# One stage for the head normalisation and the output projection of an RWKV-7 layer

## The chip, the core and the metric

The kernel runs on one core of one Trainium2 chip. The metric is the device time of one execution in microseconds. A core has TensorE (PE in the rows, with its weight loads as PEld), VectorE (DVE), ScalarE (ACT), GpSimd (POOL) and SyncE (SP), which issues most of the DMAs here; the engines run their own instruction streams and meet at semaphores.

## The reference, cut to what matters

The kernel computes two decoder layers for 1024 prompt tokens and 32 sample tokens (8 sequences of 4), 1056 tokens of width 1024, all in float32. Layer 0 is attention, layer 1 is RWKV-7 time mixing, and a gated convolutional feed-forward network (FFN) follows each. The change is in the end of the time mixing, behind the recurrence, which gives `y` (16 heads of 64):

```python
mu = jnp.mean(y, axis=-1, keepdims=True)
var = jnp.mean(jnp.square(y - mu), axis=-1, keepdims=True)
yn = ((y - mu) * lax.rsqrt(var + RK_GN_EPS)).reshape(Bt, T, D) * ln_w + ln_b
bonus = jnp.sum(rf * kh * r_k, axis=-1, keepdims=True) * vf
out = ((yn + bonus.reshape(Bt, T, D)) * g) @ w_o
...
xp = xp + rms_norm(out, norm_mix_post[i])
hp = rms_norm(xp, norm_ffn_pre[i])
```

`rf`, `kh`, `vf` and `g` come from projections that earlier stages left in DRAM.

## The kernel before

Activations lie as [128 partitions, 8 blocks of features, 1056 tokens]; a block k holds two heads. The stages around the change run one after the other, each with a barrier at its end.

**stage_rwkv_out** (tiles named `gn_`, printed below) works block by block over all 1056 tokens, in three banks of 352. SP loads the new rows of y, then `r`, `kf`, `v`, `g` of two blocks at a time, then the first 128 columns of `w_o`. First pass: PE multiplies block k of y by a centring matrix (L4093), ACT squares and copies the result (L4116, L4117), DVE makes r·r_k·kf (L4133), and PE adds both up by head (L3169, three banks at three groups of columns of the array). When all eight blocks are through, ACT takes one square root, DVE one reciprocal (L4136). Second pass: PE spreads the 16 rows over the 128 partitions of block k (L3177), and DVE scales (L4141), weighs v with the bonus (L4148), shifts (L4153) and gates (L4160 for the prompt, L4162 for the samples). The result goes to the tile `receptance`.

**stage_out** (tiles `ro_`, L1994) is shared with the attention layer. It takes chunks of 352, 352, 208 and 144 tokens, and in each chunk 8 units of 8 products (output block n, a sum over 8 input blocks) into a ring of four PSUM banks. Of each unit, ACT takes the square (L2134) and the copy (L2135), and DVE adds the square to a tally (L2159). The post-norm of a chunk runs under the products of the next one, in fixed places of each engine's program:

```python
if c >= 1 and n == 0:
    sums(c - 1)
if c >= 1 and n == 6:
    sums_new(c - 1)
```

These are PE's. ACT does `root` at n 1, `squares_new` at n 4 and `root_new` at n 7. DVE does `renew` at n 2 (a reciprocal L2164, eight multiplications L2168, two additions of the old x L2179), `fold` at n 5 (L2188) and `norm` at n 7 (a reciprocal L2192, eight multiplications L2196). Behind the last chunk the same steps run alone. At n 4 of the first chunk PE also turns the convolution taps and states of the FFN (L1947, L1949). The next stage is the up-projection of the FFN (`fup_`, L2297).

## Time and profile before

| what | value |
|---|---|
| median of 3 runs | 4816.67 us (4815.05 to 4820.21) |
| the profiled execution | 4815.52 us, its span 4813.9 us |
| PE busy over the span | 4233.9 us, 88% |
| DVE busy, ACT busy | 2855.3 us (59%), 1137.2 us (24%) |
| head normalisation, its first DMA issue to the first product | 3685.84 to 3764.80 |
| output projection, first product to the end of the last | 3764.80 to 3899.2 |
| post-norm of the last chunk, to the last DVE instruction | 3899.2 to 3916.2 |
| first product of the FFN | 3917.96 |

Times inside the span count from its start. A row of a timeline gives the start, the length from the first start to the last end of a merged group, the engine, the line, the operation and the number of instructions, and in square brackets the idle time before it and who ended it. One float32 matmul of the program is two records of PE, so a unit of 8 products is x16. One window row gives, behind its bounds and length, the busy time of PE, PEld, DVE, ACT and POOL with counts, then the granted TensorE clock as a share of its 2.4 GHz level (0.50 is 1.2 GHz), the busy share of the DMA engines, and GB/s.

### The profile page before, as it was taken

The page shows a single profiled execution, that of the slowest core. Times are in us where ns is not written, and L with a number is a line of the kernel's source. Part 1 is how long each engine was busy: PE and PEld are TensorE (multiplying, and loading weights), DVE is VectorE, ACT ScalarE, POOL GpSimd, SP SyncE. Part 2 cuts the span into 40 slices and gives each one's busy share as a digit, 9 for nine tenths or more (in the row PEclk, how much of TensorE's full clock was granted, in tenths as well). Part 3 has the DMA queues.
Part 4 walks back from the last instruction along what each step waited for, and adds up shares of the span by engine and source line. Part 5 has one row for each costly group of instructions (what it writes and reads, how often), then busy time and mean ns, then how long its engine had stood idle before and what let it go on. Part 6 is the DMA issues. An engine that isn't in the chain of part 4 may idle for free. (4 is left out here: it accounts for less than half of the span.)

```text
span 4813.9 us, 83200 instructions
## 1 busy us (share of the span) xinstructions
PE 4233.9 (88%) x33121; PEld 3228.6 (67%) x33150; DVE 2855.3 (59%) x4132; ACT 1137.2 (24%) x2177; POOL 315.1 (7%) x443
## 2 busy tenths in 40 slices
PE   8998889877767989999998999778887889999998
PEld 5565335444434778887997755477875578888897
DVE  3799665379951365556456122479986465656454
ACT  1200455344432212221101012222222122222100
POOL 0000000310035000000000000022220000000000
PEclk9999999899977999999999999899998899999999
DMA  3011000289985211111443122422214311111443
GB/s 104 22 35 52 18 1 1 51 302 363 355 255 159 87 56 44 40 38 50 130 132 102 69 100 77 164 62 56 65 38 159 83 59 35 44 44 35 114 137 115
DMA packets 558769, 463.43 MB, mean 96 GB/s; under 512 B 77553, under 2 KB 476441, under 8 KB 555274
## 3 DMA queue, kind: packets, MB, share of 16 engines
q1 hardware_dynamic: 527410, 409.31, 27.2%
q10 hardware_dynamic: 21312, 32.85, 2.0%
q0 software_dynamic: 9728, 16.80, 1.2%
q8 instruction: 226, 3.70, 0.3%
q14 instruction: 93, 0.76, 0.0%
HBM read 397.01 MB, written 61.71 MB: 95 GB/s over the span
## 5 line engine op out<-in xcount | busy, mean ns | idle before, releaser
L346 PE MATMUL proj_acc<-hT,oT 128*128 128x352 f32 x864 | 258.7, 463 | 6.2 <-SPq L320 6.2
L346 PEld LDWEIGHTS proj_acc<-hT,oT 128*128 128x128 f32 x864 | 165.6, 192 | 99.6 <-SPq L320 7.1
L2343 ACT ACTIVATE fup_c<-fup_c 128x1072 f32<-128x1072 f32 x44 | 48.3, 1097 | 503.2 <-DVEq L2391 503.2
L550 DVE TENSOR_SCALAR_CACHE_REDUCE oT<-scores,proj_cand 128x384 bf16<-128x384 f32 (+1 forms) x186 | 164.4, 943 | 1.1
L3519 POOL TENSOR_TENSOR scan_om<-scan_low,scan_level 128x512 f32<-128x512 f32 x80 | 130.8, 1646 | 394.1 <-PE scan_u L3601 297.3
L1261 DVE MAX8 sstick_best<-vtok 32x8 f32<-32x4100 f32 x32 | 141.1, 4409 | 0.0
L1264 DVE MATCH_REPLACE8 vtok<-sstick_best,vtok 32x4100 f32<-32x4100 f32 x32 | 140.8, 4401 | 0.0
L2547 PE MATMUL fdown_acc<-hidden,h 128*128 128x176 f32 x792 | 124.2, 316 | 9.5 <-SPq L2521 9.5
L2547 PE MATMUL fdown_acc<-hidden,oT 128*128 128x176 f32 x792 | 124.5, 316 | 9.1 <-SPq L2521 9.1
L1837 DVE SCALAR_TENSOR_TENSOR mixed<-xx,vectors,oT 128x352 f32<-128x352 f32 (+1 forms) x104 | 57.9, 637 | 124.2 <-PEq L95 124.2
L1174 ACT ACTIVATE sstick_kT<-sstick_tp 128x512 f32<-128x512 f32 x248 | 128.3, 596 | 3.8 <-PE sstick_tp L1067 3.5
L2547 PEld LDWEIGHTS fdown_acc<-hidden,oT 128*128 128x128 f32 x792 | 121.3, 193 | 9.8 <-SPq L2521 9.5
L2547 PEld LDWEIGHTS fdown_acc<-hidden,h 128*128 128x128 f32 x792 | 120.9, 192 | 10.0 <-SPq L2521 9.9
L2417 DVE TENSOR_TENSOR fup_u<-rstd,fup_acc_c 128x512 f32<-128x512 f32 x44 | 30.3, 689 | 162.3 <-PE fup_acc_c L2297 162.3
L2389 DVE SCALAR_TENSOR_TENSOR fup_c<-fup_u,taps,fup_c 128x1072 f32<-128x1072 f32 x88 | 117.5, 1335 | 12.2 <-DVE fup_c L2388 5.6
L2390 DVE SCALAR_TENSOR_TENSOR fup_c<-fup_u,taps,fup_c 128x1072 f32<-128x1072 f32 x88 | 117.4, 1334 | 12.0 <-DVE fup_c L2389 3.0
L2340 ACT ACTIVATE fup_u<-fup_acc_a 128x512 f32<-128x512 f32 x44 | 26.3, 597 | 343.5 <-PE fup_acc_a L2297 343.5
L3601 PE MATMUL scan_u<-scan_Tm,scan_om 64*64 64x64 f32 x2560 | 95.9, 234 | 10.8 <-DVE scan_TT L3931 6.2
L2093 PE MATMUL aout_acc<-oT,aout_w 128*128 128x352 f32 (+2 forms) x448 | 105.3, 398 | 0.0
L2404 DVE TENSOR_TENSOR fup_u<-rstd,fup_acc_c 128x528 f32<-128x528 f32 x44 | 31.0, 705 | 124.7 <-PE fup_acc_c L2297 124.7
L2093 PE MATMUL ro_acc<-receptance,ro_w 128*128 128x352 f32 (+2 forms) x448 | 102.8, 391 | 0.0
L3601 PEld LDWEIGHTS scan_u<-scan_Tm,scan_om 64*64 64x64 f32 x2560 | 90.5, 149 | 14.4 <-issue 14.2
(699 smaller groups left out, 9821.9 us busy)
## 6 DMA issues: line engine op xcount, KB each, us to landing
fup_w<-in_ffn_w_up SPq DMA_DIRECT2D x66, 512.0 KB, 4.9
oT<-in_ffn_w_down SPq DMA_DIRECT2D x48, 704.0 KB, 4.6
h<-in_ffn_w_down SPq DMA_DIRECT2D x48, 704.0 KB, 4.6
scores<-in_cache_sb_k SPq DMA_DIRECT2D x128, 256.0 KB, 5.7
qb<-in_cache_sb_k SPq DMA_DIRECT2D x128, 256.0 KB, 6.2
qi<-in_cache_sb_v SPq DMA_DIRECT2D x128, 256.0 KB, 5.9
ka<-in_cache_sb_v SPq DMA_DIRECT2D x128, 256.0 KB, 6.0
w_up_first<-in_ffn_w_up SPq DMA_DIRECT2D x22, 512.0 KB, 3.8
```

What stands on the lines that cost most here:

```text
L346: last = pe.matmul(acc[u][0:m, c, 0:CW], w[u][:, k, 0:m], hT[:, k, c * CW:(c + 1) * CW], start=(k == 0), stop=(k == KD - 1))
L550: self.mark(dve.tensor_scalar(self.junk[:, at:at + (CHOOSING[t] + 1) * P], score, at_least, 0.0, ALU.is_ge, ALU.add, accum_out=self.count[ ...
L1174: act.activation(kT[:, p % 2, :, i % 4, (i // 4) * P:(i // 4 + 1) * P], tp[t % 3][:, :].rearrange("p (f n) -> p f n", f=HP), ACT.Copy).the ...
L1261: link(dve.max(best[:, :], score))
L1264: link(dve.match_replace(score, best[:, :], score, LOW))
L1837: dve.scalar_tensor_tensor(out=m[:, k, at], in0=xx[:, k, at], scalar=column[:, k:k + 1], in1=h[:, k, at], op0=ALU.mult, op1=ALU.add).then_ ...
L2093: last = pe.matmul(acc[:, u % RING, 0:width(c)], w[n][:, k, :], src[:, k, cols(c)], start=k == 0, stop=k == KD - 1)
L2389: link(dve.scalar_tensor_tensor(out=c, in0=ubuf[u][:, 1:1 + CO], scalar=tap[1], in1=c, op0=ALU.mult, op1=ALU.add))
L2390: link(dve.scalar_tensor_tensor(out=c, in0=ubuf[u][:, 2:2 + CO], scalar=tap[2], in1=c, op0=ALU.mult, op1=ALU.add))
L2547: last = pe.matmul(bank[n], weights[:, k, :], moving[:, k, :], start=begin and k == 0, stop=k == DOWN_K - 1, skip_group_check=True)
L3519: pool.tensor_tensor(om[:, heads(g), :], low2[:, heads(g), 0, :], level[:, l, :].unsqueeze(1).to_broadcast(full), ALU.mult).then_inc(om_re ...
L3601: last = pe.matmul(spot(h, c, False), om[half(c), h, :], Tm[half(c), h, :], start=True, stop=True, skip_group_check=True)
```

## The change

Both stages become one, `stage_mix_out`, for this layer; the attention layer keeps `stage_out`. The tokens are cut into four prompt pieces of 256 and one piece of the 32 samples; a projection chunk is one prompt piece and eight samples, 264 columns. A unit of normalisation work, numbered v, is two blocks of one prompt piece (four v to a piece); the samples are one v of eight blocks. Piece 0 and the samples are normalised ahead of the first product. The centring, head sums and spreads of the next prompt piece stand between the projection units of the chunk at hand. All these go through a ring of three PSUM banks (`mid`), the head sums through one (`heads`), and both RMS sums share one (`rest`); the product ring has three banks in place of four. The tile `receptance` is gone: kf is loaded straight into x, v into the place of the old x, and the gated result goes to one of two buffers (`out`). The loads are per piece, and the eight weight blocks are issued behind those of piece 0. The taps are loaded and turned in the last chunk. `renew`, `fold`, `norm`, `root`, `squares_new` and `root_new` are as in `stage_out`, at 264 columns. The diff, cut:

```diff
-def stage_rwkv_out(nc, K, S, V, E, B, yrow, r, kf, y, follow):
...
+def stage_mix_out(nc, K, S, V, E, B, yrow, y, x, loads, x_old, gain, gain_next, first, taps, follow, save):
...
+    VR, VW, VB = (VECTORS.index(n) for n in ("r_k", "ln_w", "ln_b"))
+    RING, SQUARES, C = 3, 4, GROUPS
+    LAST = C - 1
...
+    PIECE_UNITS = (4, 1, 4, 4, 4)
+    begin = [sum(PIECE_UNITS[:i]) for i in range(len(PIECE_UNITS) + 1)]
+    SAMPLES = 1
...
+    emitted = turns(0) + turns(1) + spreads(0) + spreads(1) + [e for i in range(2, 5) for e in turns(i) + spreads(i)]
...
+        out = s.sb("out", [P, 2, KD, GW])
+        piece = s.sb("piece", [P, 3, KD, GP])
+        small = s.sb("small", [P, 5, KD, NS])
+        deviation = s.sb("deviation", [P, 2, 512])
...
+        acc = s.ps("acc", [P, RING, 512])
+        rest, heads = s.ps("rest", [P, 512]), s.ps("heads", [P, 512])
+        mid = s.ps("mid", [P, 3, 512])
...
+            load_rk(0)
+            sp.dma_start(rows, yrow).then_inc(row_loaded, 16)
+            load_rk(SAMPLES)
+            for i in (0, SAMPLES):
+                load_v(i)
+                load_g(i)
+            for n in range(KD):
+                load_w(n)
+                if n == 3:
...
+            for c in range(C):
+                i = order(c + 1)
+                if c < LAST:
+                    sp.wait_ge(headed, begin[order(c) + 1])
+                    load_rk(i)
+                    load_v(i)
+                sp.wait_ge(gated, begin[order(c) + 1])
+                if c < LAST:
+                    load_g(i)
+                else:
+                    taps.load(sp)
+                sp.dma_start(xin[:, :, cols(c)], x_old[:, :, cols(c)]).then_inc(fetched[c], 16)
+                if c >= 1:
+                    sp.wait_ge(added, 2 * c)
+                    sp.dma_start(save[0][:, :, cols(c - 1)], x[:, :, cols(c - 1)]).then_inc(save[1], 16)
...
+            sp.wait_ge(gained, 32)
+            sp.wait_ge(product, len(units))
...
+            def claim(kind, v):
+                at = emitted.index((kind, v))
+                if at >= 3:
+                    before, u = emitted[at - 3]
+                    if before == "centre":
+                        pe.wait_ge(moved, u + 1)
+                    elif before == "inverse":
+                        pe.wait_ge(scaled_y, u + 1)
+                    else:
+                        pe.wait_ge(weighed, u + 1)
+                return by_tile(slot(kind, v), v)
...
+                if v == begin[i]:
+                    if i >= 1:
+                        pe.wait_ge(rooted_y, i)
+                        pe.wait_ge(bonus_taken, i)
+                    pe.matmul(heads[:, :], K.zeros16[:, 0:P], K.zeros16[:, :], start=True, stop=False, skip_group_check=True)
+                pe.wait_ge(deviated, v + 1)
+                pe.wait_ge(weighted, v + 1)
+                for j, k in enumerate(ks):
+                    n = width(i)
+                    pe.matmul(heads[0:16, 0:n], E[:, k, :], deviation[:, v % 2, j * n:(j + 1) * n], start=False, stop=k == KD - 1,
+                              skip_group_check=True)
+                    last = pe.matmul(heads[32:48, 0:n], E[:, k, :], r_(i)[:, k, :], start=False, stop=k == KD - 1, skip_group_check=True)
+                last.then_inc(headed, 1)
...
+            def spread(v):
+                i, ks = part(v)
+                pe.wait_ge(inverted_y, i + 1)
+                pe.wait_ge(bonus_taken, i + 1)
+                for kind, rs, src in (("inverse", slice(0, 16), rstd), ("bonus", slice(32, 48), bonus)):
+                    bank = claim(kind, v)
+                    for j, k in enumerate(ks):
+                        last = pe.matmul(bank[:, j, :], B[rs, k, :], src[rs, 0:width(i)], start=True, stop=True, skip_group_check=True)
+                    last.then_inc(spread_made, 1)
...
             pe.wait_ge(centre_made, 1)
+            for v in range(begin[0], begin[1]):
+                deviate(v)
+            for v in range(begin[0], begin[1]):
+                sum_heads(v)
...
+            deviate(begin[1])
+            sum_heads(begin[1])
+            for v in range(begin[0], begin[2]):
+                spread(v)
+            for c in range(C):
+                v0 = begin[order(c + 1)] if c < LAST else None
+                if c < LAST:
+                    for v in range(v0, v0 + 3):
+                        deviate(v)
+                pe.wait_ge(gated, begin[max(order(c) + 1, 2)])
+                pe.wait_ge(complete, c + 1)
+                for n in range(KD):
+                    u = KD * c + n
+                    if c == 0:
+                        pe.wait_ge(w_loaded[n], 16)
+                    if u >= RING:
+                        pe.wait_ge(taken, u - RING + 1)
+                    for k in range(KD):
+                        last = pe.matmul(acc[:, u % RING, 0:GW], w[n][:, k, :], out[:, c % 2, k, :], start=k == 0, stop=k == KD - 1)
+                    last.then_inc(product, 1)
+                    if c >= 1 and n == 0:
+                        sums(c - 1)
+                    if c >= 1 and n == 6:
+                        sums_new(c - 1)
+                    if c == LAST and n == 4:
+                        taps.turn(pe, K, mid)
+                    if c < LAST:
+                        if n == 1:
+                            deviate(v0 + 3)
+                            sum_heads(v0)
+                            sum_heads(v0 + 1)
+                        if n == 2:
+                            sum_heads(v0 + 2)
+                            sum_heads(v0 + 3)
+                        if n == 4:
+                            spread(v0)
+                        if n == 5:
+                            spread(v0 + 1)
+                        if n == 6:
+                            spread(v0 + 2)
+                            spread(v0 + 3)
+            sums(LAST)
+            sums_new(LAST)
...
+            def take_deviation(v):
+                i, ks = part(v)
+                act.wait_ge(centred, v + 1)
+                if v >= 2:
+                    act.wait_ge(headed, v - 1)
+                act.activation(deviation[:, v % 2, 0:len(ks) * width(i)], slot("centre", v), ACT.Square).then_inc(deviated, 1)
+                if i > SAMPLES:
+                    act.wait_ge(gated, begin[1] if i == SAMPLES + 1 else begin[i])
+                act.activation(yc(i)[:, span(ks), :], by_tile(slot("centre", v), v), ACT.Copy).then_inc(moved, 1)
...
+            def root_heads(i):
+                act.wait_ge(headed, begin[i + 1])
+                if i >= 1:
+                    act.wait_ge(spread_made, 2 * begin[i])
+                act.activation(rstd[0:16, 0:width(i)], heads[0:16, 0:width(i)], ACT.Sqrt, bias=eps[0:16, 0:1], scale=1.0 / DH).then_inc(rooted_y, 1)
+                act.activation(bonus[32:48, 0:width(i)], heads[32:48, 0:width(i)], ACT.Copy).then_inc(bonus_taken, 1)
...
+                    if c < LAST and n == 1:
+                        take_deviation(v0 + 3)
+                    if c >= 1 and n == 1:
+                        root(c - 1)
+                    if c < LAST and n == 3:
+                        root_heads(order(c + 1))
+                    if c >= 1 and n == 4:
+                        squares_new(c - 1)
+                    if c == LAST and n == 5:
+                        taps.take(act, mid)
+                    if c >= 1 and n == 7:
+                        root_new(c - 1)
...
+                dve.wait_ge(spread_made, 2 * v + 1)
+                bank = by_tile(slot("inverse", v), v)
+                for j, k in enumerate(ks):
+                    last = dve.scalar_tensor_tensor(out=yc(i)[:, k, :], in0=yc(i)[:, k, :], scalar=V[:, VW, k:k + 1], in1=bank[:, j, :],
+                                                    op0=ALU.mult, op1=ALU.mult)
+                last.then_inc(scaled_y, 1)
+                dve.wait_ge(spread_made, 2 * v + 2)
+                dve.tensor_tensor(v_(i)[:, span(ks), :], by_tile(slot("bonus", v), v), v_(i)[:, span(ks), :], ALU.mult).then_inc(weighed, 1)
+                dve.wait_ge(scaled_y, v + 1)
+                dve.wait_ge(weighed, v + 1)
+                for k in ks:
+                    last = dve.scalar_tensor_tensor(out=yc(i)[:, k, :], in0=yc(i)[:, k, :], scalar=V[:, VB, k:k + 1], in1=v_(i)[:, k, :],
+                                                    op0=ALU.add, op1=ALU.add)
+                last.then_inc(shifted, 1)
+                dve.wait_ge(shifted, v + 1)
+                dve.tensor_tensor(gated_(i)[:, span(ks), :], yc(i)[:, span(ks), :], g_(i)[:, span(ks), :], ALU.mult).then_inc(gated, 1)
...
+            weight(0)
+            weight(1)
+            for i in range(2):
+                invert_heads(i)
+                for v in range(begin[i], begin[i + 1]):
+                    gate(v)
+            add_samples(0)
+            for c in range(C):
+                v0 = begin[order(c + 1)] if c < LAST else None
+                for n in range(KD):
+                    if 1 <= n < KD - 1:
+                        add_square(KD * c + n)
+                    if c == 1 and n == 1:
+                        dve.wait_ge(gained, 32)
+                    if c < LAST and n == 0:
+                        weight(order(c + 1))
+                    if c >= 1 and n == 2:
+                        renew(c - 1)
+                    if c < LAST and n == 3:
+                        invert_heads(order(c + 1))
+                    if c < LAST and n == 4:
+                        gate(v0)
+                    if c >= 1 and n == 5:
+                        fold(c - 1)
+                    if c < LAST and n == 5:
+                        gate(v0 + 1)
+                    if c < LAST and n == 6:
+                        gate(v0 + 2)
+                        gate(v0 + 3)
+                        add_samples(c + 1)
+                    if c >= 1 and n == 7:
+                        norm(c - 1)
+            renew(LAST)
+            norm(LAST)
 
...
-            r = c.enter_context(nc.sbuf_tensor("receptance", [P, KD, T], F32))
-            stage_rwkv_out(nc, K, S, V, E, B, yrow, r, x, h, [(F.w_up[:, :, :], I.rk_w_o[0].rearrange("(k p) n -> p k n", p=P)[:, :, 0:P])])
-            stage_out(nc, K, "ro", r, column_loads(I.rk_w_o[0], KD), h, x, S.x, I.norm_mix_post[1], I.norm_ffn_pre[1], F.w_up, True,
-                      F.prepare(), F.follow(), F.keep_x)
+            stage_mix_out(nc, K, S, V, E, B, yrow, h, x, column_loads(I.rk_w_o[0], KD), S.x, I.norm_mix_post[1], I.norm_ffn_pre[1], F.w_up,
+                          F.prepare(), F.follow(), F.keep_x)
```

## Rows read from the trace of the kernel before

**Rows 1.** The page, busy time of the engines.

```profile
PE 4233.9 (88%) x33121; PEld 3228.6 (67%) x33150; DVE 2855.3 (59%) x4132; ACT 1137.2 (24%) x2177; POOL 315.1 (7%) x443
```

**Rows 2.** Windows of the stage before and after the change point, core 0.

```profile
3689.70:3721.30 31.60, 27.73 (x144) 12.22 (x145) 12.54 (x9) 18.01 (x19) 0.00 (x0) 0.93 1.01 423
3721.30:3764.80 43.50, 24.05 (x96) 8.42 (x96) 39.79 (x40) 0.00 (x0) 0.00 (x0) 0.50 0.22 85
3764.80:3899.20 134.40, 127.50 (x584) 96.94 (x585) 54.12 (x81) 30.60 (x75) 0.00 (x0) 0.97 0.33 91
3899.20:3917.50 18.30, 4.70 (x22) 4.08 (x20) 12.40 (x29) 2.92 (x7) 0.00 (x0) 0.75 0.21 61
```

**Rows 3.** Timeline, opening of the head normalisation (start us, us, engine, line).

```profile
3685.84 0.33 SPq L4058 DMA_DIRECT2D gn_rows<-s_y_new  x1
...
3688.06 1.06 PE L4077 MATMUL gn_mid<-ident,gn_rows 32*128 32x32 f32 x8 [1.16 <-DMA gn_rows<-s_y_new]
...
3693.83 2.55 DVE L4133 SCALAR_TENSOR_TENSOR receptance<-receptance,vectors,h 128x1056 f32<-128x1056 f32 x2 [4.25 <-DMA h<-s_kf]
...
3717.00 1.28 ACT L4119 ACT_TABLE_LOAD   x1
```

**Rows 4.** Timeline of DVE, one round of its loop over the eight blocks.

```profile
3736.88 1.31 DVE L4141 SCALAR_TENSOR_TENSOR oT<-oT,vectors,gn_mid 128x1056 f32<-128x1056 f32 x1
...
3739.34 1.25 DVE L4148 TENSOR_TENSOR gn_v<-gn_mid,gn_v 128x1056 f32<-128x1056 f32 x1
...
3740.69 1.32 DVE L4153 SCALAR_TENSOR_TENSOR oT<-oT,vectors,gn_v 128x1056 f32<-128x1056 f32 x1
...
3741.93 1.31 DVE L4141 SCALAR_TENSOR_TENSOR oT<-oT,vectors,gn_mid 128x1056 f32<-128x1056 f32 x1
```

**Rows 5.** Timeline of PE: head sums, head spreads, and products of 264 columns.

```profile
3716.09 0.78 PE L3169 MATMUL gn_power<-gn_square,pick_heads 128*16 128x352 f32 x6
...
3721.32 1.55 PE L3177 MATMUL gn_mid<-gn_rstd,spread_heads 16*128 16x352 f32 x6 [3.87 <-DVE gn_rstd L4136]
...
3934.30 3.72 PE L2297 MATMUL fup_acc_a<-oT,w_up_first 128*128 128x264 f32 x16
...
3937.86 3.72 PE L2297 MATMUL fup_acc_c<-h,fup_w 128*128 128x264 f32 x16
```

**Rows 6.** Timeline of PE in the output projection: its start and one wait.

```profile
3764.80 6.79 PE L2093 MATMUL ro_acc<-receptance,w_up_first 128*128 128x352 f32 x16 [7.46 <-SPq L2041]
...
3771.43 4.90 PE L2093 MATMUL ro_acc<-receptance,ro_w 128*128 128x352 f32 x16
...
3872.97 1.42 PE L2084 MATMUL ro_rest<-ro_xin,ones 128*128 128x352 f32 x4 [3.74 <-DVE ro_xin L2188]
...
3874.22 4.66 PE L2093 MATMUL ro_acc<-receptance,ro_w 128*128 128x208 f32 x16
...
3878.72 2.12 PE L2093 MATMUL ro_acc<-receptance,w_up_first 128*128 128x144 f32 x16
```

**Rows 7.** Timeline of DVE: 256-wide weighing, renewing a chunk, a 144-wide reciprocal.

```profile
2607.51 3.26 DVE L3050 SCALAR_TENSOR_TENSOR vec_m<-xx,vectors,oT 128x256 f32<-128x256 f32 x8
...
3824.53 2.35 DVE L2164 RECIPROCAL rstd<-rstd 128x352 f32<-128x352 f32 x1
...
3834.08 1.15 DVE L2159 TENSOR_TENSOR ro_tally<-ro_tally,ro_square 128x352 f32<-128x352 f32 x2
...
3904.49 1.05 DVE L2164 RECIPROCAL rstd<-rstd 128x144 f32<-128x144 f32 x1
```

**Rows 8.** Groups of ACT by line, then its timeline at the end.

```profile
L2340 ACT ACTIVATE fup_u<-fup_acc_a 128x512 f32<-128x512 f32 x44 | 26.3, 597 | 343.5 <-PE fup_acc_a L2297 343.5
...
3909.39 0.68 ACT L2118 ACTIVATE ro_xin<-h 128x576 f32<-128x576 f32 x1 [0.95 <-DVE h L2179]
...
3912.40 0.38 ACT L2124 ACTIVATE rstd<-ro_rest,eps 128x144 f32<-128x144 f32 x1 [2.33 <-PE ro_rest L2084]
```

**Rows 9.** DMA issues: line, engine, count, KB each, us to landing.

```profile
ro_w<-in_rk_w_o SPq DMA_DIRECT2D x7, 512.0 KB, 7.0
```

319 lines of the change are left out of this document (217 added, 102 removed).

## The prediction

> **What bounds the kernel now.** I read the busy times of the page first: PE is busy 88% of the span [rows 1], so as a rule time goes or comes where PE does. Then the windows around the change [rows 2]. The reader is to see three stretches there. In the normalisation the spreading pass lasts 43.5 us, PE's clock is granted at 0.50 (1.2 GHz) and DVE is busy 39.8 us of it: DVE bounds it, and PE is mostly waiting. In the projection PE is busy 127.5 of 134.4 us at clock 0.97: PE bounds it. Behind the last product neither is full: a chain of dependent steps. From the stage's first DMA issue at 3685.8 [rows 3] to the first product at 3764.8 [rows 6] are 79.0 us, the products last 134.4 us, and the chain behind them 17.0 us to the last DVE instruction (its window of 18.3 us [rows 2] holds also the change of stage, 1.3 us, which stays). That is 230.4 us, and all that the change can reach. DVE is idle 80 us of the 134.4 [rows 2]: the change puts normalisation there. But PE has no such room, and the PE work of the normalisation moves into the stretch that PE bounds. So I price three new stretches: the head up to the first product, four chunks, the tail.
>
> **Unit prices.** Products: a unit of 264 columns has the pace 3937.86 - 3934.30 = 3.56 us at full clock [rows 5], that is 0.445 a matmul, so 0.43 for one of 256. Four chunks of eight units are 114 us, what the 1056 columns cost before, so the widths alone change nothing there. Centring, a v: two matmuls, 0.86 us. Head sums: three matmuls of 352 on three groups of array columns take 0.78 us together, where one after the other would be three times 0.59 [rows 5]; so they run side by side. The new code has pairs (rows 0 and 32 of `heads`); I take a pair as one matmul, 0.44 us, 0.88 a v; the other bound is 1.76. Spreads: three of 352 at half clock take 1.55 us [rows 5], where one alone streams 1.17; side by side too. The new code issues two for the inverse, then two for the bonus at another row group, so only the middle two overlap: 1.3 us a v alone, 2.1 for two v in a row; the other bound is 1.7 and 3.4. The centring of 4 v is 3.4, the sums 3.7 with the zeroing, the spreads 1.3 + 1.3 + 2.1 = 4.7: **11.8 us of PE for each piece**. Sums of squares at 264 columns: four matmuls, 1.8 us a chunk.
>
> DVE: eight multiplications of 256 with two tensors take 3.26 us [rows 7], 0.41 each. Against the 1.31 us of 1056 [rows 4] the rest is 0.15 us for the instruction and 1.04 ns a column, so 512 columns are 0.68. A wait for the engine's own last result costs 0.10 (3740.69 - 3739.34 - 1.25) [rows 4]. `gate(v)` is then 0.82 + 0.68 + 0.10 + 0.84 + 0.10 + 0.68 = 3.2 us, 13 a piece. Before, the same columns cost 9.8 us: (3741.93 - 3736.88) x 2048/1056 [rows 4]. A reciprocal is 2.35 us at 352 and 1.05 at 144 [rows 7], 6.25 ns a column: 1.75 at 256, 1.80 at 264. `renew` took 3834.08 - 3824.53 = 9.55 at 352 [rows 7]; 88 columns fewer in the reciprocal, eight multiplications and two additions of four blocks are 2.0 less: 7.5. `fold` is 2.0 and `norm` 1.8 + 3.4 = 5.2 by the same slopes. ACT: 0.60 us for 512 columns [rows 8], so 1.1 a v with the wait between; a unit of 264 is taken 0.6 us after it ends.
>
> **The head.** The rows of y are now issued behind r and kf of piece 0 (2.1 MB, as much as the first four loads before), whose like was there 8.0 us after the start (3693.83) [rows 3]. PE turns the rows only then (1.06 us [rows 3]): 9.1. Centring of four v at half clock at first, then full: 14.2. ACT's third square waits for the first head sums (`headed`), so the sums end at 18.3. Table load 1.28 [rows 3], root and copy: 19.4; DVE's reciprocal 21.2; first spread at half clock 23.3. Four gates of 3.2: 36.2. The samples' root waits for all spreads of piece 0 but runs under these gates; their reciprocal (0.35), their spread (1.3), and 8 + 1 + 8 + 1 narrow DVE instructions (3.6) do not: 41.4, and with `add_samples` **41.6 us** to the first product, against 79.0. The weight blocks are hidden: they stand in the queue behind 4.6 MB, are 4.2 MB themselves (7.0 us to landing each when issued in a row [rows 9]), and at the 423 GB/s of the old loads [rows 2] all is there 23 us after the start; at half that rate, since the runs are shorter now, at 44. The next piece's r and kf (2.1 MB) lie behind them: 28, or 54 at half the rate, against the 51 (41.6 + 9.8) at which PE wants the first head sum. I take no wait; the other bound is 4 us of it, one to one in chunk 0.
>
> Two rules of the Trainium skill bear here. The table load took 1.28 us, and the next ACTIVATE began in the same 0.01 us [rows 3]. ScalarE: Activation LUTs (What ACT_TABLE_LOAD costs) adds about 1.38 us of drain; with it the head would be 43.0; the trace shows none. The sample slices are runs of 128 bytes, and DMA: Bandwidth & Descriptors (Specifications) wants 512 bytes or more for line rate; the trace before has no row for such a load here. If its four small loads took twice their bytes' time it would be 0.5 MB more, an estimate from that page: 1.2 us, inside the cover.
>
> **The chunks, PE against DVE.** Chunk 0: 28.5 + 11.8 + 0.9 of waits (the last bonus spread claims the bank that DVE's third scaling frees) = 41.2; the first unit ran at half clock before, 6.63 against 4.73 us [rows 6], and will again: + 1.8 = **43.0**. Chunk 1 from its first product: units 0 to 2 with a sum and head sums end at 14.4. ACT was held by `headed` until 10.2, DVE gets the third square at 15.1, and `renew` runs to 23.0, the tally to 23.4. Only then comes `invert_heads`: 25.2. PE is ready for the first spread at 23.3 and **waits 1.9 us**: a new wait, below the 3.74 us that halved the clock in [rows 6]. Gates end at 29.6, 36.4, 40.4 and 43.6, PE's last unit at 42.5, the centring of the next piece at 45.1: **45.1**. Chunk 2 has no next centring and waits for the last gate: **44.0**. `norm` runs 4 us into the next chunk; behind it wait the weighing and thus the head sums at 8.9, free by 4.9. DVE works 35.4 of 45.1 us (3.3 weighing, 2.6 tallies, 7.5, 1.75, 13 gates, 0.3, 2.0, 5.2). Chunk 3: 28.5 + 1.8 + 3.2 for the taps = **33.5**. Together 165.6 against 134.4. The old 134.4 holds waits of 3.7 and 3.2 us and 1.8 of half clock (4.66 for a unit of 208 columns that takes 2.82) [rows 6]; these go, and about as much comes.
>
> **The tail.** It works on 264 columns in place of 144, and both RMS sums share a bank, so `norm(2)` goes first. ACT's `root_new(2)` 1.35 after the last product, `norm(2)` to 6.6, `renew(3)` to 14.2, the last squares (1.05; 0.68 before [rows 8]) 15.35, the last four sums at half clock 3.9 (before 2.3 = 3912.40 - 3909.39 - 0.68 [rows 8]) 19.2, root 0.5, `norm` 5.2: **24.9 us** against 17.0.
>
> **Sum.** 41.6 + 165.6 + 24.9 = 232.1 against 230.4: + 1.7 us. The profiled execution took 4815.52 us, 1.6 above its span; so 4817.2 for it, and 1.15 more for the median: **4818.4 us**. What is won (37.4 in the head) is paid by PE (31.2) and by the tail (7.9). I call 0.2%, 9.6 us, what a measurement can tell from no change.
>
> **Rivals.**
> - *The waits close, faster.* Head at full clock and with gates of 2.9 us: 38; no wait at the spreads of chunks 1 and 2 (2 x 1.9, 2 x 0.5) and none for the last gate (1.5); no half clock in unit 0 (1.8). That is 3.6 + 6.3 + 1.8 = 11.7 less: 4806.7. For it: DVE has 10 us of slack a chunk. Against it: each wait is fixed by the order of `renew` before `invert_heads`. It decides from 11.3 on, so nearly all must come. Chance 0.18.
> - *The pairs do not run side by side, slower.* 16 x 0.88 for the sums and some 2.2 a piece for spreads, 14.1 + 8.8 less 3 in the head that ACT hides: + 20, 4838. For it: pairs at rows 0 and 32 appear nowhere in the trace. Against it: triples do. Decides from + 7.9, a third of it. Chance 0.12.
> - *DVE bounds chunks 1 and 2, slower.* If a gate costs 3.6 (each small instruction's wait 0.1 more) the head grows 1.6 and the spread's wait passes the 3.7 us at which the clock fell; then 1.9 + 1.8 a chunk, later gates 1.6 a chunk, and norms that push the weighing: + 11, 4829. It decides once the wait doubles. Chance 0.14.
> - *The loads of piece 1 are late, slower.* All runs are 128 bytes to 1 KB where they were 4 KB. At 0.4 of the old rate r and kf land at 66, the head sums wait 15 us less the 2 that the last gate leaves: + 13, 4831. It decides from + 7.9, that is below 0.45 of the rate. Against it: the cover. Chance 0.04.
>
> **How the numbers follow.** The even trade has 0.52. Faster by over 0.2% 0.18, slower 0.30, within 0.52. The range takes in the faster rival's 4806.7 with 4 us for its own error, and the 4838 of the dearest: 4803 to 4840; the likeliest case's own range is 4810 to 4827.
>
> **What would show it.** The first product 41 to 42 us after the stage's first DMA; products from it to the last in 165 us; 25 behind. A head sum pair at 0.44 us pace. PE idle 1.9 us ahead of the first spread in chunks 1 and 2, ended by DVE's reciprocal of `ro_rstd`, and none for a DMA. A clock near 1.00 in the chunks. I am wrong if the head is over 45 us, if a chunk with a next piece lasts over 48 or under 42, or if another stage changes.

## The result and the profile after

The kernel after takes 4830.93 us (median of 20 runs, 4823.36 to 4839.59) beside 4816.26 us of the kernel before (20 runs, 4804.61 to 4823.32): ratio 1.0033, 95% interval 1.0026 to 1.0039. It is slower by 0.33%, some 15 us. The forecast was 4818.4 us with a range of 4803 to 4840: the range holds the time, the likeliest case (within 0.2%, its own range 4810 to 4827) does not, and none of the four rivals gave the mechanism.

The profiled execution has a span of 4827.4 us, 13.5 more than before. I read the stage first, from its first DMA issue to the first product of the FFN: 232.1 us before (3685.84 to 3917.96), 247.9 after. The other stages make 4579.5 us against 4581.8, so nothing slower happens outside. The page, busy time of the engines, answers to [rows 1]:

```profile
PE 4261.5 (88%) x33313; PEld 3265.2 (68%) x33313; DVE 2875.0 (60%) x4246; ACT 1139.6 (24%) x2203; POOL 318.5 (7%) x443
```

The windows of the kernel after: most of the head, its end with chunk 0, then chunks 1, 2 and 3, then what is behind the last product. They answer to [rows 2]:

```profile
3684.60:3730.00 45.40, 31.04 (x175) 23.08 (x176) 22.20 (x61) 7.48 (x15) 0.60 (x4) 0.61 1.03 286
3730.00:3775.40 45.40, 45.23 (x218) 34.62 (x217) 22.25 (x48) 11.62 (x30) 0.00 (x0) 0.97 0.33 101
3775.40:3822.50 47.10, 45.55 (x219) 34.73 (x218) 28.03 (x50) 12.52 (x32) 0.00 (x0) 0.96 0.46 148
3822.50:3870.30 47.80, 46.30 (x207) 34.59 (x206) 32.34 (x62) 10.17 (x25) 0.00 (x0) 0.89 0.21 64
3870.30:3905.70 35.40, 35.40 (x185) 29.79 (x183) 16.98 (x28) 8.91 (x22) 0.00 (x0) 0.95 0.22 62
3905.70:3930.80 25.10, 7.97 (x21) 5.66 (x20) 17.72 (x29) 4.17 (x7) 0.00 (x0) 0.67 0.20 65
```

PE is busy nearly all of the chunks, as forecast, and DVE has room in each. But chunk 2 has a granted clock of 0.89 with 46.3 of its 47.8 us busy. Beside the terms of the prediction:

| stretch | before, us | predicted | after |
|---|---|---|---|
| head, to the first product | 79.0 | 41.6 | 48.6 |
| chunks 0 to 3 | 134.4 | 43.0 + 45.1 + 44.0 + 33.5 = 165.6 | 42.2 + 47.1 + 47.8 + 35.4 = 172.4 |
| tail, to the last DVE instruction | 17.0 | 24.9 | 25.2 |

The tail is right, chunk 0 within 1 us; 7.0 us are missing in the head and 7.7 in chunks 1 to 3.

**Chunks.** The forecast waits are there, shorter than 1.9 us. PE in the kernel after, chunks 1 and 2, spreads and the units of products right behind them:

```profile
3800.79 0.48 PE L4236 MATMUL ro_mid<-ro_rstd,spread_heads 16*128 16x256 f32 x1 [1.38 <-DVE ro_rstd L4400]
3800.81 0.48 PE L4236 MATMUL ro_mid<-ro_bonus,spread_heads 16*128 16x256 f32 x1
3801.11 0.37 PE L4236 MATMUL ro_mid<-ro_rstd,spread_heads 16*128 16x256 f32 x1
...
3801.86 3.83 PE L4286 MATMUL ro_acc<-ro_out,ro_w 128*128 128x264 f32 x16
...
3812.30 1.02 PE L4236 MATMUL ro_mid<-ro_rstd,spread_heads 16*128 16x256 f32 x4
3813.50 1.12 PE L4236 MATMUL ro_mid<-ro_bonus,spread_heads 16*128 16x256 f32 x4 [0.17 <-DVE ro_piece L4414]
3814.55 5.51 PE L4286 MATMUL ro_acc<-ro_out,ro_w 128*128 128x264 f32 x16
...
3847.82 0.48 PE L4236 MATMUL ro_mid<-ro_rstd,spread_heads 16*128 16x256 f32 x1 [1.32 <-DVE ro_rstd L4400]
...
3848.89 5.51 PE L4286 MATMUL ro_acc<-ro_out,ro_w 128*128 128x264 f32 x16
...
3863.62 6.81 PE L4286 MATMUL ro_acc<-ro_out,ro_w 128*128 128x264 f32 x16
```

Three things stand in these rows. Inverse and bonus spreads start 0.02 us apart: the pair runs side by side, and a v is over in 3801.86 - 3800.79 = 1.07 us where I had priced 1.3. That holds for three v of each piece. In the last one the bonus spreads wait until DVE's scaling frees their bank, so they start behind the four records of the inverse and not beside them: 3814.55 - 3812.30 = 2.25 us. And the same sixteen records of a unit take 3.83 us once, then 5.51, 5.51 and 6.81. Windows of the kernel after, each pair just ahead of a fall of the clock and behind it; the middle pair is at the first spread of chunk 2:

```profile
3811.30:3815.10 3.80, 3.63 (x19) 2.59 (x19) 3.02 (x8) 0.00 (x0) 0.00 (x0) 1.00 0.34 120
3815.10:3818.50 3.40, 3.40 (x9) 2.66 (x8) 3.26 (x7) 0.00 (x0) 0.00 (x0) 0.50 0.02 5
3845.40:3849.20 3.80, 2.48 (x14) 1.58 (x14) 2.77 (x5) 2.61 (x4) 0.00 (x0) 1.00 0.59 204
3849.20:3852.60 3.40, 3.40 (x9) 2.67 (x8) 2.92 (x6) 0.00 (x0) 0.00 (x0) 0.50 0.26 90
3859.10:3862.90 3.80, 3.63 (x20) 2.61 (x19) 3.02 (x8) 0.67 (x2) 0.00 (x0) 0.99 0.00 0
3862.90:3869.70 6.80, 6.80 (x17) 4.82 (x16) 4.59 (x10) 0.00 (x0) 0.00 (x0) 0.50 0.31 58
```

Ahead of the first and the third of these falls PE was busy 3.63 of 3.80 us at full clock, mostly with the spreads of the last two v, matmuls of 16 rows of the array. Ahead of the second it was busy 2.48 of 3.80 us: there stand the wait of 1.32 us and the spreads of the first v. Then the clock is granted at 0.50 (1.2 GHz) under full products. There are four such stretches in the chunks: 3.4 us from 3815.1, 3.4 from 3849.2, 6.8 from 3862.9 and 3.4 from 3893.6, the last behind the turning of the taps (16 x 16). Together 17.0 us at half clock, so 8.5 lost. [Rows 6] of before have one, behind a wait of 3.74 us.

**Head.** PE, then DVE, at its end:

```profile
3694.38 1.06 PE L4260 MATMUL ro_rest<-ident,ro_out 32*128 32x32 f32 x8 [17.86 <-DMA ro_out<-s_y_new]
...
3721.91 2.98 PE L4236 MATMUL ro_mid<-ro_rstd,spread_heads 16*128 16x32 f32 x13 [3.59 <-DVE ro_rstd L4400]
...
3725.16 2.96 PE L4236 MATMUL ro_mid<-ro_bonus,spread_heads 16*128 16x32 f32 x13
3728.05 5.36 PE L4210 MATMUL ro_mid<-oT,ro_centre 128*128 128x256 f32 x12
3733.24 1.05 PE L4286 MATMUL ro_acc<-ro_out,w_up_first 128*128 128x264 f32 x4
```

```profile
3721.53 0.33 DVE L4400 RECIPROCAL ro_rstd<-ro_rstd 16x32 f32<-16x32 f32 x1
3725.67 1.35 DVE L4414 SCALAR_TENSOR_TENSOR ro_small<-ro_small,vectors,ro_mid 128x32 f32<-128x32 f32 x8 [3.81 <-PE ro_mid L4236]
3728.16 0.42 DVE L4418 TENSOR_TENSOR ro_small<-ro_mid,ro_small 128x256 f32<-128x256 f32 x1 [1.13 <-PE ro_mid L4236]
...
3730.57 0.20 DVE L4431 COPY ro_out<-ro_small 128x64 f32<-128x64 f32 x1
```

The rows of y are turned 9.8 us after the start, 1.8 later than forecast. The samples, from the reciprocal to the copy, take 3730.77 - 3721.53 = 9.2 us where I summed 5.3: DVE waits 3.81 and 1.13 us for PE's narrow spreads. And then PE, with the copy done at 3730.77, centres three v of the next piece until 3733.24 before it comes to its first product: 2.5 us.

**Tail.** PE waits 10.28 us for the second squares, since ACT needs `renew(3)` and DVE does `norm(2)` first:

```profile
3918.34 6.74 PE L4255 MATMUL ro_rest<-ro_xin,ones 128*128 128x264 f32 x16 [10.28 <-ACT ro_xin L4341]
```

### The profile page after: what moved, and what is told of

The parts are those of the page before. It is cut to its first block and busy times, and to the rows that moved or that the text cites. A ratio compares the mean times of both kernels' runs of the same rounds, so it can differ in the third digit from the quotient of the medians.

```text
span 4827.4 us, 83733 instructions
## 1 busy us (share of the span) xinstructions
PE 4261.5 (88%) x33313; PEld 3265.2 (68%) x33313; DVE 2875.0 (60%) x4246; ACT 1139.6 (24%) x2203; POOL 318.5 (7%) x443
## 3 DMA queue, kind: packets, MB, share of 16 engines
q8 instruction: 227, 3.72, 0.3%
## 5 line engine op out<-in xcount | busy, mean ns | idle before, releaser
L4286 PE MATMUL ro_acc<-ro_out,ro_w 128*128 128x264 f32 x448 | 112.8, 411 | 0.0
L4286 PEld LDWEIGHTS ro_acc<-ro_out,ro_w 128*128 128x128 f32 x448 | 89.3, 202 | 21.9 <-issue 5.2
```

The lines of the kernel that those rows point to most:

```text
L4286: last = pe.matmul(acc[:, u % RING, 0:GW], w[n][:, k, :], out[:, c % 2, k, :], start=k == 0, stop=k == KD - 1)
```

## The experiments

Theory A: the head's excess is the samples' chain and the order around it; the chunks' excess is the clock, which falls behind PE work that uses few rows of the array although PE is busy. Rivals: the waits at the spreads, or the chunk widths, cost the chunks' time. All ratios are against the kernel before, in the same job (its medians there 4816.11, 4817.44 and 4818.05 us). The ratio is estimated over the runs and isn't that of the two medians; it differs most in e6, whose medians give 1.0017. In the table: head from the first DMA issue to the first product; products to the modelled end of the last; behind, to the FFN's first product; one profiled execution of each.

| kernel | median us | ratio (95%) | head | products | behind | sum |
|---|---|---|---|---|---|---|
| before | 4816.26 | 1 | 79.0 | 134.6 | 18.6 | 232.1 |
| after | 4830.93 | 1.0033 (1.0026 to 1.0039) | 48.6 | 172.5 | 26.8 | 247.9 |
| e1 chunks alone | 4812.25 | 0.9992 (0.9983 to 1.0001) | 78.9 | 127.4 | 25.5 | 231.7 |
| e2 as changed, one run | 4835.52 | | 50.0 | 174.5 | 26.2 | 250.7 |
| e3 samples' own columns | 4825.82 | 1.0019 (1.0009 to 1.0030) | 44.7 | 175.9 | 26.6 | 247.1 |
| e4 spread on all rows | 4826.56 | 1.0024 (1.0014 to 1.0033) | 50.6 | 169.8 | 26.5 | 246.9 |
| e5 head only | 4819.65 | 1.0001 (0.9992 to 1.0010) | 35.6 | 175.3 | 26.4 | 237.3 |
| e6 invert before renew | 4825.73 | 1.0010 (1.0001 to 1.0020) | 50.1 | 167.4 | 26.5 | 243.9 |
| e7 all orders | 4819.16 | 1.0003 (0.9994 to 1.0012) | 36.7 | 174.4 | 23.2 | 234.2 |
| e8 all orders, full rows | 4812.19 | 0.9988 (0.9979 to 0.9997) | 35.2 | 169.8 | 23.1 | 228.0 |
| e9 before, tail order | 4810.74 | 0.9989 (0.9980 to 0.9998) | 78.9 | 134.5 | 16.2 | 229.6 |
| e10 changed, tail order | 4824.70 | 1.0020 (1.0011 to 1.0029) | 48.9 | 170.8 | 23.1 | 242.7 |
| e11 chunks, tail order | 4809.14 | 0.9981 (0.9973 to 0.9990) | 78.7 | 127.3 | 21.9 | 227.9 |

e2 is the kernel after once more: two profiles of one kernel differ by 2.8 us in this sum, 1.4 of it in the head and 2.0 in the products, which have one half-clock stretch more; so a difference of 2 us between two rows proves nothing.

**e1, the chunks alone.** The kernel before, with chunks of 264 for this layer only.

```diff
-                      F.prepare(), F.follow(), F.keep_x)
+                      F.prepare(), F.follow(), F.keep_x, (264, 264, 264, 264))
```

> The kernel before with only the projection chunks of this layer cut as four of 264 in place of 352, 352, 208 and 144; both stages stay. If the chunk widths are a part of the loss (theory A), their chain behind the last product grows by 6 to 8 us (17.0 before, 24 here), against which the two PE waits of 3.7 and 3.2 us and the 1.8 us of half clock in the old projection go: the sum is within 2 us of before. If the chunks cause most of the loss (rival), the kernel is 8 us or more slower than before.

The products take 7.2 us less, since the waits of 3.74 and 3.15 us ahead of the second sums are gone; what is behind takes 6.9 more. The sum is 0.4 us less, as expected: the widths cost nothing. This kernel has one half-clock stretch of 3.4 us behind the taps too, and PE was busy all of the 3.80 us ahead of it (3783.50 to 3787.30). The run also showed me what the chunks do alone: every us that the merge spends in PE comes on top of 127, not of 134.

**e2, the changed kernel again.**

> The changed kernel once more, for a second trace. If the units at half clock (behind a spread, behind the taps) are fixed by what PE does there, at least three of the same four units take 5 us or more again. If they fall by chance, they stand at other places. Head 48 to 49 us, tail 25 in both cases.

All four places have a half-clock stretch again (from 3819.2, 3856.8, 3870.4 and 3897.7), and there is a fifth, from 3805.6, behind the first spread of chunk 1. So the places aren't chance; whether the first spread of a chunk is one of them varies from run to run.

**e3, the samples in columns of their own.** `rstd` and `bonus` get 32 columns more, so the samples' root and reciprocal need not wait for the spreads of piece 0, and both reciprocals go ahead of the gates.

```diff
-            for i in range(2):
-                invert_heads(i)
+            invert_heads(0)
+            invert_heads(1)
+            for i in range(2):
...
-                if i >= 1:
+                if i > SAMPLES:
                     act.wait_ge(spread_made, 2 * begin[i])
```

> The changed kernel, with columns of their own for the samples' reciprocal and bonus, so that their root and spread no longer wait for the spreads of piece 0. If the samples' chain is what lengthened the head (theory A), the first product comes 4 to 5 us sooner after the first DMA issue (48.6 to 44), and DVE has no wait of 3.8 us ahead of the samples' scaling. If PE's centring of the next piece holds it anyway (rival), it comes at most 1 us sooner.

The head falls by 3.9 us, just under the 4 to 5 expected. PE spreads the samples while DVE still gates, and DVE's wait for it is 0.29 us in place of 3.81 and 1.13:

```profile
3718.06 1.35 DVE L4417 SCALAR_TENSOR_TENSOR ro_small<-ro_small,vectors,ro_mid 128x32 f32<-128x32 f32 x8
3719.70 0.42 DVE L4421 TENSOR_TENSOR ro_small<-ro_mid,ro_small 128x256 f32<-128x256 f32 x1 [0.29 <-PE ro_mid L4239]
```

In its profile 3.4 us come back in the chunks, which have 23.8 us at half clock where the kernel after has 17.0; half of the difference is that 3.4. The ratio is 0.0014 below that of the kernel after, 7 us; the medians differ by 5.1.

**e4, spreads on all rows.** `B`, `rstd` and `bonus` are zeroed once and the spreads multiply all 128 rows in place of 16. A matmul streams as many columns as before, over zeros in the other 112 rows; what PE loses is that pairs can't run side by side. The zeroing of `B` stands in an earlier stage.

```diff
-                        last = pe.matmul(bank[:, j, :], B[rs, k, :], src[rs, 0:width(i)], start=True, stop=True, skip_group_check=True)
+                        last = pe.matmul(bank[:, j, :], B[:, k, :], src[:, 0:width(i)], start=True, stop=True, skip_group_check=True)
```

> The changed kernel, with every spread made on all 128 rows of the array, the unused rows being zeros; pairs can then not run side by side, so each v costs PE up to 0.7 us more, 8 to 11 us for all. If little work in the array lets the clock fall (theory A), no unit of products behind a spread takes over 4.5 us any more, the granted clock of the three chunks with spreads rises from 0.89 to 0.97 towards 0.99, and chunks 1 and 2 get longer by less than 2 us. If the 1.3 us waits of PE do it (rival), units of 5 us stay behind the first spread of a chunk.

PE in chunk 1 of e4, and its windows, roughly by chunk:

```profile
3803.94 1.13 PE L4240 MATMUL ro_mid<-ro_rstd,spread_heads 128*128 128x256 f32 x4 [1.38 <-DVE ro_rstd L4405]
3804.91 1.03 PE L4240 MATMUL ro_mid<-ro_bonus,spread_heads 128*128 128x256 f32 x4
...
3809.33 1.03 PE L4240 MATMUL ro_mid<-ro_rstd,spread_heads 128*128 128x256 f32 x4
3810.19 1.03 PE L4240 MATMUL ro_mid<-ro_bonus,spread_heads 128*128 128x256 f32 x4
3811.05 3.72 PE L4291 MATMUL ro_acc<-ro_out,ro_w 128*128 128x264 f32 x16
...
3818.09 1.03 PE L4240 MATMUL ro_mid<-ro_bonus,spread_heads 128*128 128x256 f32 x4
```

```profile
3735.50:3780.00 44.50, 44.50 (x217) 36.03 (x216) 20.43 (x42) 10.01 (x26) 0.00 (x0) 1.00 0.28 84
3780.00:3825.00 45.00, 43.62 (x212) 34.96 (x211) 26.60 (x46) 11.86 (x29) 0.00 (x0) 1.00 0.42 132
3825.00:3871.00 46.00, 44.22 (x213) 35.14 (x212) 33.19 (x63) 11.34 (x28) 0.00 (x0) 1.00 0.21 70
3871.00:3906.00 35.00, 34.22 (x179) 28.70 (x178) 16.26 (x28) 8.62 (x22) 0.00 (x0) 0.95 0.29 73
```

A v now costs 3811.05 - 3809.33 = 1.72 us. Only the three v of a piece that ran side by side lose by it; the last one took 2.25 us before and takes as much as the others now. A piece's spreads take 7.00 us in chunk 1 (1.83 + 1.72 + 3.45) in place of 5.35 (1.07 + 1.07 + 3.21), and over the three pieces PE has 4.9 us more. The unit behind takes 3.72 us, as at full clock. The waits of 1.38 and 1.32 us are unchanged. Yet the products are 2.7 us shorter than in the kernel after: 13.6 us less at half clock are worth 6.8, and 4.9 - 6.8 = - 1.9, within 1 us. The one half-clock stretch left in the chunks is behind the taps, which this kernel doesn't touch. Chunks 1 and 2 are 0.5 and 3.3 us shorter.

Here is the same place as in the middle pair of windows above, the first spread of chunk 2 with its wait of 1.32 us, now on all rows:

```profile
3848.00:3851.80 3.80, 2.48 (x11) 1.84 (x11) 2.76 (x5) 2.62 (x4) 0.00 (x0) 1.00 0.58 202
3851.80:3855.20 3.40, 3.40 (x17) 2.90 (x17) 2.94 (x6) 0.00 (x0) 0.00 (x0) 1.00 0.27 92
```

PE is busy the same 2.48 of 3.80 us in both kernels, and only behind the spreads on 16 rows does the clock fall. So a wait of 1.3 us by itself doesn't lower it, and the narrow spreads are needed.

In the times alone e4 and the kernel after are not surely apart: the medians differ by 0.09%, and the intervals of their ratios overlap. The granted clock is clearer, since every timed run has its mean over the span: 0.9386 on average in the 20 runs of the kernel after (0.937 to 0.941), 0.9415 in the 10 of e4 (0.939 to 0.945).

**e5, the head only.** e3, and the rows of y issued ahead of r and kf, and only the first v of piece 1 centred ahead of the first product, the other two behind its first unit.

```diff
+            sp.dma_start(rows, yrow).then_inc(row_loaded, 16)
             load_rk(0)
-            sp.dma_start(rows, yrow).then_inc(row_loaded, 16)
...
-                    for v in range(v0, v0 + 3):
+                    for v in range(v0, v0 + (1 if c == 0 else 3)):
                         deviate(v)
```

> The samples' own columns, and further: the rows of y are loaded ahead of r and kf of piece 0, and of the next piece's centring only the first v stands ahead of the first product, two v behind unit 0. If the head is lengthened by three separate terms (theory A), the first product comes 40 to 42 us after the first DMA issue: 44.7 less 1.8 for the rows and less 2 to 3 for the centring; the kernel is within 0.1% of before. If the chain of DVE gates alone sets the head (rival), it stays over 43.

35.6 us, 13.0 less than after, with 2.8 of it back in the products, where two centrings now are. The first head sums come at 3696.55, 10.4 us after the start. The head is over 4 us shorter than expected, since the expectation took only 1.8 us off for the rows of y. Issued first they are turned 2.3 us after the start (3688.43 - 3686.16) in place of 9.7 in e3, and the gates start 7.2 us sooner. What the sums wait for then is kf, which DVE can weight only from 3695.52. The head alone takes the whole loss away (1.0001).

**e6, the reciprocal before `renew`.** In the changed kernel the roots and the reciprocal of the next piece stand at n 2, ahead of `renew`.

```diff
+                    if c < LAST and n == 2:
+                        invert_heads(order(c + 1))
                     if c >= 1 and n == 2:
                         renew(c - 1)
-                    if c < LAST and n == 3:
-                        invert_heads(order(c + 1))
```

> The changed kernel with the heads' root and reciprocal of the next piece moved ahead of renewing the chunk before, so that PE does not wait for the reciprocal. If the narrow PE work and not the wait lowers the clock (theory A), the two waits of 1.3 us go (under 0.3 each) but at least two units of products behind spreads still take 5 us or more; the gain is 2 to 4 us. If the waits lower it (rival), no such unit is left in chunks 1 and 2, and the gain is 7 us or more.

No wait for the reciprocal is left, only 0.50 us for DVE's scaling in each of the two chunks, and the products fall by 5.1 us in the profile. But this profile has also 10.2 us at half clock in the chunks where after has 17.0, which is 3.4 of the 5.1; what is left, 1.7, is what the waits were worth. Two half-clock stretches behind spreads were expected, and there is one, from 3864.0. The median is 5.2 us below that of the kernel after, 2 to 4 expected, and the ratio's interval reaches down to 1.0001.

Neither theory alone fits that, so I counted. Seven profiles have narrow spreads (after, e2, e3, e5, e6, e7, e10), two have full-row ones (e4, e8). How often does a half-clock stretch begin within 2.2 us of the first spread of a chunk, or at or behind its last two v?

| spreads | wait ahead of the first | first spread | last two v |
|---|---|---|---|
| 16 rows, chunks 1 and 2 of after, e2, e3, e5, e10 | 1.3 to 1.4 us | 7 of 10 | 10 of 10 |
| 16 rows, chunks 1 and 2 of e6, e7 | none | 0 of 4 | 3 of 4 |
| 16 rows, chunk 0 of all seven | none | 0 of 7 | 1 of 7 |
| 128 rows, chunks 1 and 2 of e4 | 1.3 to 1.4 us | 0 of 2 | 0 of 2 |
| 128 rows, chunks 1 and 2 of e8, chunk 0 of both | none | 0 of 4 | 0 of 4 |

So the 3.2 us of narrow spreads at the end of a piece lower the clock in chunks 1 and 2 with no wait ahead (only 0.17 or 0.50 us stand inside them), and the 1.07 us of the first v only together with its wait. The wait is therefore a part of the cause at one of the places, and e6 loses its stretches there with the wait. Running side by side is not what does it: the head sums of a piece run in pairs too, two v in 1.84 us, but on all 128 rows, and no half-clock stretch follows them in any of these profiles.

**e7 and e8, all of it.** e7 is e5 and e6 with the tail's order turned (`renew(3)`, then `norm(2)`); e8 is e7 with the full-row spreads of e4.

```diff
-                    if c >= 1 and n == 7:
+                    if 1 <= c < LAST and n == 7:
                         norm(c - 1)
             renew(LAST)
+            norm(LAST - 1)
```

> All changes of order together: own columns, rows first, late centring, reciprocal ahead of renewing, and in the tail the last chunk is renewed before chunk 2 gets its second norm, which then runs while PE and ACT make the last sums. By theory A the head is 41, chunks 1 and 2 lose the waits, the tail is 20 to 21 in place of 25: 16 us less than the changed kernel, 4815, level with before (0.9985 to 1.001). If the half clock behind spreads eats what the waits give back (rival), it stays at 1.001 or more.

> The same with the spreads on all 128 rows of the array. By theory A the clock stays at its higher level in the chunks, which gave 4 us on the changed kernel although PE had more to do: 4810 to 4813, faster than before by 0.1%. If the earlier gain of these spreads came from elsewhere (rival), it is within 1 us of the run with the orders alone, or slower.

e7 has 17 us at half clock in the chunks (3809.6, 3857.4, 3888.1) besides its first unit, e8 only 3.4 behind the taps besides its own. e7's ratio, 1.0003, is in the range expected, and its head is 4 us shorter, as e5's was. Windows of e8, chunks 1 and 2:

```profile
3762.00:3807.00 45.00, 44.85 (x219) 36.44 (x219) 27.89 (x51) 12.84 (x31) 0.00 (x0) 1.00 0.45 142
3807.00:3852.00 45.00, 44.40 (x215) 35.73 (x215) 33.78 (x63) 12.11 (x29) 0.00 (x0) 1.00 0.22 73
```

The full rows are again a gain on top, 4.6 us of products and 0.15% in the medians: 7.0 us, and 3.7 to 11.8 when the runs of the two, made in one job, are resampled. The mean granted clock goes from 0.9396 (11 runs) to 0.9427 (11 runs). e8 is faster than both kernels. Is that the merge, or what was put right around it?

**e9, e10, e11: the tail's order without the merge.** e9 is the kernel before with the diff of e7 in `stage_out`, in both layers; e10 the changed kernel with it alone; e11 is e1 with the diff in both layers.

> The kernel before, with one order changed in stage_out, which both layers run: behind the last chunk DVE renews chunk 3 first and does norm(2) after it. Theory A (the tail's order is worth what DVE's own rows say, whatever the stage is): the reciprocal that stood at 3904.49 starts where norm(2) stood, behind the root at 3900.68, 3.8 us earlier, and norm(2), 4.3 us, runs while ACT and PE make the second sums; so 3.8 us less in each layer, 7.6 in all, ratio 0.9984. Then the gain of the changed kernel with all orders and full rows (0.9988) is no more than this order gives without merging any stages. Rival B (the gain came from the merge): ratio 0.9995 or above, since another wait takes the place of norm(2).

> The changed kernel with the tail's order alone (renew(3) ahead of norm(2)). With all orders the wait of PE for the second squares fell from 10.3 to 6.9 us. Theory A (the terms add up): the tail is 3.4 us shorter than the changed kernel's, nothing else moves, ratio against before 1.0026. Rival B (the terms are tied to each other): ratio 1.0033 as the changed kernel's, the 3.4 us being lost in norm(2), which then delays norm(3).

> The kernel before with four chunks of 264 in this layer and the tail's order in both layers. Theory A: the chunks alone gave 4812.25 us (0.9992); norm(2) on 264 columns is 5.2 us and leaves the tail of this layer as far as the second sums hide it (3.4 to 5.2), and 3.8 go in the attention layer: 7 to 9 us less, ratio 0.9975. Rival B: no less than the kernel before with the tail order (0.9984), the longer tail of the wide last chunk taking back what the chunks give.

PE's last sums, in e9 and in e11; [rows 8] have their squares in the kernel before:

```profile
3901.89 3.87 PE L2084 MATMUL ro_rest<-ro_xin,ones 128*128 128x144 f32 x16 [4.56 <-ACT ro_xin L2118]
```

```profile
3896.55 5.98 PE L2084 MATMUL ro_rest<-ro_xin,ones 128*128 128x264 f32 x16 [6.93 <-ACT ro_xin L2118]
```

The order gives 2.4 us in this stage of e9, where 3.8 were expected, because a new wait comes: ACT's last root writes the tile that `norm(2)` reads, and waits for it. ACT in e9:

```profile
3907.01 0.38 ACT L2124 ACTIVATE rstd<-ro_rest,eps 128x144 f32<-128x144 f32 x1 [3.63 <-DVE oT L2196]
```

The timed runs give 5.3 us [1.0 to 9.6] over both layers. In e10 it is 3.7 us behind the products, 3.4 expected. e11's ratio is 0.9981 for 0.9975 expected. It has the lowest median of the study, and its stage takes 227.9 us beside e8's 228.0, one profile each. So with everything around it put right, no gain of the merge can be seen here: it takes 43.5 us out of the head (78.7 to 35.2) and puts 42.5 into the products (127.3 to 169.8). (e11 has its tail's gain in the attention layer too, which e8 hasn't; the stage's sums don't contain it. e8 with that order in both layers was not run.)

## Where the prediction held and where it failed, point by point

- **That the range holds the time is luck.** Its upper end, 4838, was set by the rival in which pairs don't run side by side, and they do; nothing in it stood for the clock. By the prediction's own signs it failed in two places: the head is over 45 us, and the clock in the chunks isn't near 1.00.
- **The trade itself was right.** PE pays in the chunks for what the head saves. Head sums in pairs ran side by side at the pace priced, 0.43 against 0.44 us. Spreads did in three v of four; a piece's spreads took 5.35 us with their 0.17 of wait, where I had 4.7, and 0.9 of waits beside it in chunk 0. Without the 8.5 us of half clock the products would be 172.4 - 8.5 = 163.9, against 165.6 predicted, 1.8 of which stood for a first unit at half clock that came out at full clock: the half clock of the head ended at 3733.2, with the first product at 3733.24. PE's 11.8 us a piece is therefore right in sum.
- **The step that failed in the chunks** is "waits 1.9 us: a new wait, below the 3.74 us that halved the clock". I took the idle time ahead as what decides, for lack of another row, and put the half clock of the chunks at nothing but the first unit. The waits came (1.38 and 1.32). On full rows nothing followed them (e4), but in front of spreads on 16 rows the clock fell in 7 of 10 cases, and behind the last two v of a piece it fell with only 0.50 us of wait among them (e7). That made 17.0 us at half clock, + 8.5, in a stretch forecast at a clock near 1.00. e4 and e8 show it by removing the narrow shape, in e4 at 4.9 us of extra PE work. The Trainium skill, TensorE: Matmul & The Clock Gate (What's actually happening), says that the clock follows how busy PE has been recently, and gives idle time as what lets it fall. The fall at 3849.2 has idle time ahead, 1.32 of 3.80 us; ahead of those at 3815.1 and 3862.9 PE was busy 3.63 of 3.80 us, and there these traces don't bear out idle time as the reason.
- **The terms of the head that were mis-sized**: the samples' chain, 9.2 for 5.3 (+ 3.9; I priced their sixteen spreads as one v of 1.3 us, and they took 3728.05 - 3721.91 = 6.1 us at half clock, a record of 32 columns each 0.21 us); the rows of y, 9.8 for 8.0 (+ 1.8), since they stand behind r and kf; the centring of three v between the last gate and the first product (+ 2.5), which my sum doesn't hold: in PE's order it stands behind the samples' spreads and ahead of that product. That is + 8.2 with gates of 3.10 us for 3.2 and small terms the other way, - 1.2, for + 7.0. e3 and e5 take 3.9 and then 9.1 us out, 13.0 in all: more than these terms, since e5's rows of y come ahead of r and kf and not only as early as forecast.
- **The tail was right**: 25.2 for 24.9, with the wait for `norm(2)` in it, which e7, e10 and e11 take out.
- **The half-clock stretches paid by the old kernel** ("these go, and about as much comes"): that they go is right by e1, whose products are 7.2 us shorter; what comes is more than forecast by the clock, as above.
- **A slip in the DVE prices**: 0.41 us at 256 columns and 1.31 at 1056 give 1.13 ns a column, not 1.04. It moves 512 columns by 0.02 us; they took the 0.68 forecast.
- **The rivals**: DVE never bounds a chunk (28.0 of 47.1 and 32.3 of 47.8 us busy, where I had 35.4 of 45.1); no PE wait in the chunks is for a DMA; pairs do overlap; the waits shrank by 1.1 us together and not to nothing. The mechanism that came was not among them.
- **The sum**: + 7.0 head, - 0.8 chunk 0, + 2.0, + 3.8 and + 1.9 chunks 1 to 3, + 0.3 tail: 246.3 for 232.1, + 14.2. By it the forecast would have been 4832.6 us; 4830.93 was measured.

What stays open: why the last two v lower the clock in 13 of 14 cases in chunks 1 and 2 and in 1 of 7 in chunk 0, why a first spread behind its wait does so in 7 of 10 cases, and why a stretch lasts 3.4 us in one place and 6.8 in another. That the number of rows is what counts, and not something else that goes with it in e4 (the spreads also run one after the other, 4.9 us longer), is argued from the head sums and the taps and has no run of its own.

## What to carry to other kernels

Filling an idle engine under a stretch that another engine bounds is only a gain if the work that moves along with it isn't the bounding engine's own: here 43.5 us of head became 42.5 us of products. When narrow matmuls (few rows) are put between full ones, look at the granted clock of the units behind them, and try the same product on all rows with zeros: it costs the pairs that ran side by side and can give back more (4.9 us paid, 6.8 back in e4). Read the order of steps behind the last product by which result the next engine waits for; turning two calls there won 0.11% (e9), as much as the restructuring did with all its repairs (0.12%, e8, that same order included).

## What the runs showed of the hardware

- TensorE's clock fell to 0.50 (1.2 GHz) behind 3.8 us in which PE was busy 3.63, 3.0 us of them with matmuls on 16 rows (3811.34 to 3814.55, less 0.17 of wait); with the same matmuls on 128 rows (zeros in the rest) it stayed at 1.00 through three windows of some 45 us (e4).
- Waits of 1.3 to 1.4 us ahead of a v of spreads on 16 rows were followed by 0.50 in 7 of 10 cases; the same waits ahead of full-row spreads (2 cases) and the same spreads without a wait (11 cases) never were.
- Two matmuls at row groups 0 and 32, issued two and two, run side by side where both banks are free: four of 256 columns in 1.07 us, while on full rows one after the other they took 1.72 (e4).
- A spread of 32 columns onto 128 took 0.21 us a record at half clock, 16 matmuls 6.1 us. Spreads of 256 columns, eight times as many, took 1.07 us for four at full clock.
- The table load took 1.28 us in the kernel after too (3704.26), with the next ACTIVATE at 3705.55: no drain behind it.
